# Adding the two expert results of each token in the transfer that reads them

**Trace summary.** One profiled execution on the slowest core, in us unless ns is written; L12 is line 12 of the kernel. 1 busy time (PEld: TensorE's weight loads), 2 busy tenths in 40 slices (PEclk: granted clock), 3 DMA queues, 4 the chain that ended last, 5 costly groups with the idle time before them and its releaser, 6 DMA issues.

```text
span 1273.8 us, 21812 instructions
## 1 busy us (share of the span) xinstructions
PE 1154.2 (91%) x8677; PEld 1042.1 (82%) x8677; DVE 565.9 (44%) x844; ACT 423.7 (33%) x726; POOL 111.3 (9%) x183
## 2 busy tenths in 40 slices
PE   4999999999999999999999899999986998888870
PEld 4999999999999999999999899899974655444430
DVE  4347357376375384474573655453236010000005
ACT  4435235243353253352352433222241221111112
POOL 0001001010010010010010010000001322212210
PEclk9999999999999999999999999999956999988885
DMA  5232111211121121111121021388260999999926
GB/s 189 67 119 69 55 68 53 69 58 64 51 72 49 68 69 62 57 57 59 64 67 67 24 83 52 125 302 320 100 269 14 385 414 415 417 417 417 411 97 224
DMA packets 45864, 192.39 MB, mean 151 GB/s; under 512 B 7725, under 2 KB 10301, under 8 KB 33137
## 3 DMA queue, kind: packets, MB, share of 16 engines
q1 hardware_dynamic: 34304, 171.06, 35.7%
q0 software_dynamic: 6240, 12.43, 2.6%
q10 hardware_dynamic: 5264, 8.13, 1.7%
HBM read 180.22 MB, written 19.23 MB: 157 GB/s over the span
## 4 chain that ended last, share of the span: by engine, by line
PE 73%; DMA 11%; DVE 5%; ACT 4%; issue 4%; SPq 2%; ACTq 0%; POOLq 0%; DVEq 0%; POOL 0%
PE proj L651 31%; DMA ring<-in_w_down 9%; PE proj L1017 6%; PE proj L1398 5%; PE wideA L409 5%; PE proj L960 4%; PE wideB L401 3%; PE wideB L415 2%; PE wideB L1419 2%; PE small L1017 2%; SPq L1640 2%; PE small L1206 1%; DMA xin<-in_x 1%; PE wideB L446 1%; PE wideA L447 1%
## 5 line engine op out<-in xcount | busy, mean ns | idle before, releaser
L651 PE MATMUL proj<-xnh,whi 128*128 128x288 f32 x1152 | 347.3, 301 | 6.4 <-DVE xnl L1853 6.3
L651 PE MATMUL proj<-xnl,whi 128*128 128x288 f32 x1152 | 346.6, 301 | 0.0
L651 PE MATMUL proj<-xnh,wlo 128*128 128x288 f32 x1152 | 346.3, 301 | 0.0
L651 PEld LDWEIGHTS proj<-xnh,whi 128*128 128x128 f32 x1152 | 217.2, 189 | 7.4 <-issue 5.7
L651 PEld LDWEIGHTS proj<-xnl,whi 128*128 128x128 f32 x1152 | 217.2, 189 | 0.0
L651 PEld LDWEIGHTS proj<-xnh,wlo 128*128 128x128 f32 x1152 | 217.1, 188 | 0.0
L1398 PE MATMUL proj<-ring,xT 128*64 128x256 f32 x1056 | 139.2, 423 | 31.0 <-DMA ring<-in_w_down 24.4
L1398 PEld LDWEIGHTS proj<-ring,xT 128*64 128x64 f32 x1056 | 89.3, 152 | 70.9 <-DMA ring<-in_w_down 27.1
L663 DVE TENSOR_TENSOR wlo<-wraw,whi 128x1024 fp32r<-128x1024 f32 x72 | 95.1, 1321 | 47.6 <-ACT whi L659 46.6
L1501 DVE TENSOR_TENSOR hid<-proj,hgate 64x256 f32<-64x256 f32 x33 | 14.1, 428 | 178.3 <-ACT hgate L1468 178.3
L659 ACT ACTIVATE whi<-wraw 128x1024 fp32r<-128x1024 f32 x72 | 75.9, 1054 | 43.7 <-PE proj L651 33.3
(11 more groups left out here) (319 smaller groups left out, 1862.8 us busy)
## 6 DMA issues: line engine op xcount, KB each, us to landing
wraw<-in_w_in SPq DMA_DIRECT2D x72, 512.0 KB, 3.4
ring<-in_w_gate SPq DMA_DIRECT2D x33, 1024.0 KB, 19.3
ring<-in_w_up SPq DMA_DIRECT2D x33, 1024.0 KB, 25.6
ring<-in_w_down SPq DMA_DIRECT2D x33, 1024.0 KB, 29.1
wraw<-in_w_out SPq DMA_DIRECT2D x24, 512.0 KB, 4.4
scr_gate<-gate ACTq DMA_DIRECT2D x16, 288.0 KB, 2.1
fy<-scr_y SPq DMA_DIRECT2D x8, 512.0 KB, 6.7
gate<-scr_gate SPq DMA_DIRECT2D x8, 288.0 KB, 2.8
```

The lines of the kernel that those rows point to most:

```text
L651: mm = pe.matmul(out, w[:, kc, :], x[:, kc, hh * HALF:(hh + 1) * HALF], start=(j == 0), stop=(j == 23))
```

**Starting point.**

| what | us |
|---|---|
| median of three runs | 1281.88 (1280.31 to 1283.01) |
| the profiled execution's own time | 1276.18 |
| its span | 1273.8 |
| PE busy | 1154.2 (91%) |
| DVE busy | 565.9 (44%) |
| ACT busy | 423.7 (33%) |
| POOL busy | 111.3 (9%) |
| reads of the two tables | 10 issues, 4.7 MB (8 of 512 KB, 2 of 256 KB) |

**Reference program.**

```python
x = x + mix                                  # kept per token
# hier_moe: each token has 2 of 32 experts, each expert result scaled by its coefficient
x = x + sum_of_two_scaled_expert_results
return rmsnorm(x, final_g)                   # x * rsqrt(mean(x*x) + eps) * g
```

**Change tried.** The reads into `fy` by SyncE and the ten additions on VectorE are gone. VectorE now waits for the last scatters and signals GpSimd by a small copy; GpSimd issues ten indirect gathers (first table, all five units; then the second table, all five units), each of whole 4 KB rows, which add what they read to `x2` in SBUF in the transfer itself. The row numbers come from a new integer tile `own_row`, made by one more VectorE operation in the routing chain. ScalarE's square of a unit waits for both gathers of that unit.

```diff
-ROUTE_STEPS = R_FURTHER + 7
+ROUTE_STEPS = R_FURTHER + 8
...
+        own_row = sb(p3, "own_row", [P, 2, UNITS], I32)
...
-        fy = [[sb(p5, f"fy0_{c}", [P, D]) for c in range(UNITS)], None]
         fsq = sb(p5, "fsq", [P, D])
-        p5.close()
-        p5 = area(AT_RING5)
-        fy[1] = [sb(p5, f"fy1_{c}", [P, D]) for c in range(UNITS)]
...
+                link(dve.tensor_scalar(own_row[:, :, :],
+                                       misc[:, M_PLACE:M_PLACE + 4 * UNITS]
+                                       .rearrange("p (k u v) -> p k u v", k=2, v=2)[:, :, :, 1],
+                                       0.5, -1.0, ALU.mult, ALU.add))
...
-            further_blocks(dve, further)
+            count = further_blocks(dve, further)
+
+            dve.wait_ge(e_out[0], 16 * count + 8 * EXPERTS)
+            dve.wait_ge(e_out[1], 8 * EXPERTS)
+            dve.tensor_copy(small_sb[0:1, 59:60], epsq[0:1, 1:2]).then_inc(f_sum, 1)
...
-                act.wait_ge(f_add, c + 1)
+                act.wait_ge(f_y[c], 32)
...
         def phase5_vector(dve):
             dve.wait_ge(f_x, 16)
             for c in range(UNITS):
-                r = frames(c)
-                dve.wait_ge(f_y[c], 32)
-                dve.tensor_tensor(fy[0][c][r, :], fy[0][c][r, :], fy[1][c][r, :], ALU.add).then_inc(f_sum, 1)
-                dve.wait_ge(f_sum, c + 1)
-                dve.tensor_tensor(fx[c][r, :], fx[c][r, :], fy[0][c][r, :], ALU.add).then_inc(f_add, 1)
-                if c > 0:
-                    normed(dve, c - 1)
-            normed(dve, UNITS - 1)
+                normed(dve, c)
...
-            count = further_blocks(sp, further)
-            sp.wait_ge(e_out[0], 16 * count + 8 * EXPERTS)
-            sp.wait_ge(e_out[1], 8 * EXPERTS)
-            for c in range(UNITS):
-                rows = frames(c).stop
-                for k in range(2):
-                    first = 2 * (k * TOK + c * P)
-                    sp.dma_start(fy[k][c][0:rows, :],
-                                 scr_y[first:first + 2 * rows, :].rearrange("(t n) d -> t (n d)", n=2)).then_inc(f_y[c], 16)
+            further_blocks(sp, further)
...
+            pool.wait_ge(f_sum, 1)
+            by_token = scr_y.rearrange("(t n) d -> t (n d)", n=2)
+            for k in range(2):
+                for c in range(UNITS):
+                    r = frames(c)
+                    wait(pool, f_y[c], 16 * k)
+                    pool.indirect_dma_start(fx[c][r, :], None, by_token[:, :],
+                                            bass.IndirectOffsetOnAxis(own_row[r, k, c:c + 1], axis=0),
+                                            compute_op=ALU.add).then_inc(f_y[c], 16)
```

More of the change, by code:

```diff
@@ L810, in encoder_layer @@
         f_y = [sem(f"f_y{c}") for c in range(UNITS)]
-        f_sum, f_add = sem("f_sum"), sem("f_add")
+        f_sum = sem("f_sum")
         f_out = sem("f_out")
```

**Estimate beforehand.** VectorE was taken to pace the old end until 1270.0; instead, doubled traffic of 22.6 us from about 1249.5 lands at 1272, plus 3.1 us norm and 3.8 us store: span 1279, forecast 1287.5 us, range 1281 to 1302.

**After the run.** The edit cost 0.63% of the run time.

| | before | after |
|---|---|---|
| median of 17 runs each | 1281.86 us (1270.43 to 1284.49) | 1290.82 us (1278.99 to 1295.29) |
| ratio after to before, 95% interval | | 1.0063 (1.0038 to 1.0087) |
| profiled execution: own time, span | 1276.18, 1273.8 us | 1291.97, 1289.8 us |
| DVE busy | 565.9 us | 554.8 us |
| POOL busy | 111.3 us | 126.3 us |

The kernel became slower by 0.63%, 8.1 us with an interval of 4.9 to 11.2 us. VectorE has 11.1 us less to do in the whole, and it bought nothing.

The account below looks back on a forecast made before the run.

Parts of the forecast that it names:

- VectorE's additions, 12.3 us: Kernel end: ten additions, 1.23 us each, on the VectorE that sets the pace until 1270.0; the change removes them.
- The gate: Before the gathers: VectorE signals GpSimd only after its further-block tests, the last starting at 1247.6; first gather about 1248.3.
- twice the traffic of the 4.7 MB at 418 GB/s: Gathers at the end: addition reads two operands per value, so 9.4 MB take 22.6 us from about 1249.5, landing at 1272.
- What follows the landing of the last unit: Kernel end: 3.1 us of norm and 3.8 us of store after the last unit lands, span ending at 1279.
- The issue pace: GpSimd at the end: ten gather issues at 1.33 us each, putting the tenth at 1260.3.
- The other side: Gathers at the end: full-rate additions hidden under issues, end at 1272.8, whole time 1281 us; chance of within 0.2%: 0.24.

**Why the prediction was right, and which terms were off.**

**The main cause.** The kernel is slower because the addition inside the transfer about halves the rate of the ten transfers that read the experts' results, and these lie on the path to the end. The end part (from the end of ScalarE's last copy of an expert block to the end of the span) grew from 31.35 to 40.91 us; the same gathers without the addition (a kernel that leaves the two sums out) brought it back to 32.34 us, at 0.171 us a packet. With the addition the DMA engines moved 199 GB/s at full load, and one packet took 0.306 us; the plain reads of the kernel before moved 418 GB/s at 0.158 us a packet. Contiguous transfers with the addition, without row indices, were as slow as the gathers (at most 212 GB/s, end part 40.67 us).

**What bounded the old kernel.** The prediction said that VectorE's additions, 12.3 us, set the pace, and that taking them away is worth little. That was right: the gathers without the addition gave 32.34 us against 31.35, so even a free addition would not have won in this order of gathers. The old order started working on the first unit (128 of the 576 token rows) as soon as its two reads were there, 8.2 us after the last block's copy; the reads of the later units, at full rate, hid behind VectorE's work on the earlier ones.

**The gate.** The prediction said that VectorE's signal would come late because VectorE first ends its loop of tests for further blocks, with the first gather 2.8 us behind the landing of the scatters. Measured: 2.97 us. With VectorE's loop written out as single tests the first gather started 2.3 us earlier and the end came 2.5 us earlier (38.39 us), so this term is real and in full on the path.

**The rate.** The step "twice the traffic of the 4.7 MB at 418 GB/s", marked as an estimate, held nearly: 199 GB/s were measured for the gathers in the middle of the phase against the 209 assumed, and 208 to 212 for contiguous transfers with a later stretch at 175. The prediction set beside it the Trainium skill, Collectives: The Full Stack, "Why ReduceScatter is half of AllGather", which says of a ring collective that its addition needs two source reads and that the rate is half for that; these runs agree on the rate, for a transfer within one core. That the second operand's read is the reason is not shown here: the trace shows as many packets as without the addition (7552 on the software queue in both), each 1.8 times as long (0.306 us against 0.171).

**What was mis-sized.** The prediction put the end 5 to 6 us later and the end part grew by 9.56 us. It had the last unit there at 1272, 29.6 us after the last block's copy; measured were about 34.1 us (1283.0). The DMA view of the changed kernel, 1257.2 to 1283.0, says where the 4.6 us went (queue: packets, MB, share of 16 engines; q0 has the gathers, q10 the stores of finished units):

```profile
q0 software_dynamic: 1312, 4.72, 97.7%
q10 hardware_dynamic: 189, 0.73, 6.9%
```

The data began to flow at 1257.2, 8.3 us after the copy, where 7.05 were assumed: 1.3 us. The stores were the term left out: they go through the same DMA engines as the last gathers, and 0.73 MB of them had moved before the last unit was there, 6.9% of 25.8 us, 1.8 us. The other 24.0 us are the gathers' own, 4.72 MB at 197 GB/s, where 22.5 us were assumed: 1.5 us. This split is worked out from one trace; no run took the stores away. What follows the landing of the last unit was put at 6.9 us and took 6.8.

**The issue pace.** The prediction took 1.33 us an issue from gathers without addition; with it an issue takes 1.53 us and, with nothing to wait for, the next one comes 1.85 us after it. This didn't matter, since the transfers took longer: with contiguous transfers, issued in 0.86 us each, the end stayed where it was.

**The other side.** The prediction's way to no change, full rate under the issues, is near what the kernel without the addition did: an end part of 32.34 us against the 31.35 us of before, and a whole time not told apart from before (ratio 0.9964, 0.9926 to 1.0001). The prediction had this case end at 1272.8, an end part of 30.35 us; measured was 2.0 us more. It let the last unit's arrival set the end; in the run the first unit was complete only with the sixth of ten gathers, 18.9 us after the last copy, and from there ScalarE's pace of about 1.75 us a unit set it. Whether another order of the gathers would win without the addition was not run.

**A rival that fell.** The changed kernel reads the whole first table before the second, so its first unit is complete only 25.0 us after the last block's copy. With the gathers in another order it was complete at 20.3 us, and the end part was 42.06 us, not shorter: the DMA engines stayed full at 197 to 202 GB/s, and the arrival of the last units sets the end.

**What to carry to other kernels.**

Work that moves into a transfer is not free: ask what the DMA engines do at that time, and if the transfer is on the path, charge the addition with what it costs there; here it about doubled the time of a packet. An engine that looks like the bottleneck of a phase may hide transfers of nearly the same length behind it; take its work away and these set the end, so add up the bytes of the phase at the measured rate, with the stores that run at the same time. And when a wait moves to another engine, look at what that engine still has to go through before it gets there: here 16 tests that find nothing, 8 us of a loop, of which 2.3 us came after the last result had landed.

**What the runs showed of the hardware.**

- An addition in the transfer, float32, HBM to SBUF, in 4 KB rows, DMA engines full: 199 GB/s by gathers and 208 to 212 GB/s contiguous (175 in one stretch), against 418 GB/s for plain reads. A packet of a gather took 0.306 us with the addition and 0.171 us without, with the same number of packets; one of a plain read took 0.158 us.
- Issuing such a gather takes GpSimd 1.53 us on average, 0.94 us without the addition; a contiguous one with the addition takes 0.86 us.
- Sixteen tests of a count in a loop took VectorE 8.0 us (first to last test, 0.53 us each); GpSimd went through its 16 remaining tests, written out in a row, in about 1.1 us after its last scatter was issued (to 1245.3 in the kernel before).
- Gathers without the addition ran at 301 to 325 GB/s while issues came every 1.25 us, each for 512 KB, which would allow 419 GB/s, and then at 282 GB/s with full DMA engines (share 1.04). Why they stayed below is open.
